# Feed-forward tiles 4 to 21: both halves of a split, normed x in one product of 512 columns

### Which function is being tuned?

```python
def rms_norm(x, g):
    y = xf * lax.rsqrt(jnp.mean(xf * xf, axis=-1, keepdims=True) + RMS_EPS)
    return y * g
...
for i in range(DEPTH):                       # DEPTH = 2
    ...
    h = h + heads @ w_out[i]
    hn = rms_norm(h, norm_ffn[i])
    gu = hn @ w_gate_up[i]                   # 1024 x (2 x 2816)
    h = h + (jax.nn.silu(gu[..., :D_FF]) * gu[..., D_FF:]) @ w_down[i]
...
mod = cs @ w_ada[l] + b_ada[l]               # second block: the modulation sums
```

### What does the change do?

From tile 4 on, gate and up products read a normalised x (gain and RS applied by VectorE in tiles 0 to 3), whose high and low parts lie so that one product takes both: 512 columns, high weights by high x into the first half of a PSUM bank, high weights by low x into the second. Low weights by high x is added to the first half as before. ScalarE then copies the second half to SBUF and VectorE adds the first, in place of the multiplication by RS. The loop starts at tile 4 instead of tile 2 on ScalarE and VectorE, so it has 8 turns per layer instead of 9; the modulation sums are divided 24 and 24 between the layers (27 and 21 before), and within a tile they follow the splits of all three weight blocks.

```diff
+UNNORMED = 4
+TURNS = (NF - 2 - UNNORMED) // 2
+ADA_FF0 = ADA_SLOTS * TURNS
...
+            def split_wide(bank, u, i, x):
+                pe.wait_ge(hi_ready, i * RING + (u + 1))
+                for k in range(KC):
+                    mm = pe.matmul(PS[:, bank, :].rearrange("p (s t) -> p s t", s=2), hi_of(u)[:, k * P:(k + 1) * P],
+                                   x[:, :, k, :], start=(k == 0), stop=(k == KC - 1), skip_group_check=True)
+                    if k == 0:
+                        mm.then_inc(split_begun, 1)
+                pe.wait_ge(units_begun, i * RING + (u + 1))
+                for k in range(KC):
+                    mm = pe.matmul(PS[:, bank, 0:T], lo_of(u)[:, k * P:(k + 1) * P], x[:, 0, k, :], start=False,
+                                   stop=(k == KC - 1), skip_group_check=True)
+                return mm
...
+                pe.wait_ge(ffn_lo, 2 * (layer + 1))
                 with pe.Fori(0, (NF - 4) // 2) as i:
...
ScalarE:
+                def gate_part(f, par):
+                    act.wait_ge(gate_ready, f + (base + 1))
+                    act.wait_ge(silu_done, f + (base - 1))
+                    act.activation(GS[:, par, :], PS[:, ff_bank(layer, 0, par), T:2 * T], ACT.Copy).then_inc(gate_half, 1)
+                def up_part(f, par):
+                    act.wait_ge(up_ready, f + (base + 1))
+                    act.wait_ge(ff_ready, f + (base - 1))
+                    act.activation(US[:, par, :], PS[:, ff_bank(layer, 1, par), T:2 * T], ACT.Copy).then_inc(up_half, 1)
...
+                with act.Fori(0, TURNS) as i:
                     for m in range(2):
+                        f = i * 2 + (m + UNNORMED)
                         split_hi(u + 3 * m, i)
-                        silu(i * 2 + (m + 2), m, True)
+                        gate_part(f, m)
+                        silu(f, m, True)
                         split_hi(u + 3 * m + 1, i)
-                        product_hi(i * 2 + (m + 2), m, True)
+                        up_part(f, m)
+                        product_hi(f, m, True)
                         split_hi(u + 3 * m + 2, i)
...
VectorE:
+                def add_gate(f, par):
+                    ve.wait_ge(gate_half, f + ((NF - UNNORMED) * layer - UNNORMED + 1))
+                    ve.tensor_tensor(GS[:, par, :], PS[:, ff_bank(layer, 0, par), 0:T], GS[:, par, :], ALU.add).then_inc(gate_scaled, 1)
+                def add_up(f, par):
+                    ve.wait_ge(up_half, f + ((NF - UNNORMED) * layer - UNNORMED + 1))
+                    ve.tensor_tensor(US[:, par, :], PS[:, ff_bank(layer, 1, par), 0:T], US[:, par, :], ALU.add).then_inc(up_scaled, 1)
+                def normed_lo(chunks):
+                    cs = slice(chunks.start, chunks.stop)
+                    ve.wait_ge(ffn_hi, KC * layer + chunks.stop)
+                    ve.tensor_tensor(FXL[:, cs, :], XN[:, cs, :], FXH[:, cs, :].bitcast(F32), ALU.subtract).then_inc(ffn_lo, 1)
...
                 def looped(u, i, m):
-                    scale_gate(i * 2 + (m + 2), m, True)
+                    f = i * 2 + (m + UNNORMED)
+                    add_gate(f, m)
                     split_lo(u + 3 * m, i)
-                    product(i * 2 + (m + 2), m, True)
-                    product_lo(i * 2 + (m + 2), m, True)
+                    add_up(f, m)
+                    product(f, m, True)
+                    product_lo(f, m, True)
                     split_lo(u + 3 * m + 1, i)
+                    split_lo(u + 3 * m + 2, i)
...
                             looped(u, i, m)
                             for a in ((0, 1) if m == 0 else (2,)):
                                 ada_sum(...)
-                            split_lo(u + 3 * m + 2, i)
```

More of the change, by code:

```diff
@@ L39 @@
 ADA_SLOTS = 3
-ADA_FF0 = ADA_SLOTS * (NF - 4) // 2
+UNNORMED = 4
+TURNS = (NF - 2 - UNNORMED) // 2
+ADA_FF0 = ADA_SLOTS * TURNS
 SPLITS = 3
@@ L248, in two_blocks @@
         FA = PR
+        FX = attn_split[:, 2:4]
+        FXH, FXL = FX[:, 0], FX[:, 1]
         late_split, = beneath("late_split", [P, 1, 2 * D])
@@ L379, in two_blocks @@
         gate_scaled, up_scaled = sem("gate_scaled"), sem("up_scaled")
+        gate_half, up_half = sem("gate_half"), sem("up_half")
+        ffn_normed, ffn_hi, ffn_lo = sem("ffn_normed"), sem("ffn_hi"), sem("ffn_lo")
         gate_ready, up_ready, silu_done, ff_ready, down_done = (
@@ L945, in early_gate_up, with gate_up @@
                             chunk_sum(7)
-                def gate_up(f, par, u, i):
+                def gate_up(f, par, u, i=None):
                     for which, (scaled, done) in enumerate(((gate_scaled, gate_ready), (up_scaled, up_ready))):
+                        bank = ff_bank(layer, which, par)
                         pe.wait_ge(scaled, f + (base - 1))
-                        mm = split_T(PS[:, ff_bank(layer, which, par), 0:T], u + which, i, XH, XL)
+                        if i is None:
+                            mm = split_T(PS[:, bank, 0:T], u + which, None, XH, XL)
+                        else:
+                            mm = split_wide(bank, u + which, i, FX)
                         mm.then_inc(done, 1)
@@ L978, in feed_forward @@
                 for m in range(2):
-                    gate_up(m + 2, m, u + 3 * m, None)
+                    gate_up(m + 2, m, u + 3 * m)
                     down(m + 1, 1 - m, u + 3 * m + 2, None)
                 u += 6
+                pe.wait_ge(ffn_lo, 2 * (layer + 1))
                 with pe.Fori(0, (NF - 4) // 2) as i:
@@ L1447, in feed_forward, with normed_hi @@
                 base = NF * layer
+                def gate_part(f, par):
[6 more added lines that the diff above has]
+                    act.activation(US[:, par, :], PS[:, ff_bank(layer, 1, par), T:2 * T], ACT.Copy).then_inc(up_half, 1)
+                def normed_hi(chunks):
+                    for c in chunks:
+                        act.wait_ge(ffn_normed, KC * layer + c + 1)
+                        act.activation(FXH[:, c, :], XN[:, c, :], ACT.Copy).then_inc(ffn_hi, 1)
                 def silu(f, par, waits):
@@ L1475, in feed_forward @@
                 product_hi(1, 1, False)
+                normed_hi(range(0, 4))
                 split_hi(u + 7)
-                u += 8
-                with act.Fori(0, (NF - 4) // 2) as i:
+                split_hi(u + 8)
+                silu(2, 0, True)
+                split_hi(u + 9)
+                product_hi(2, 0, True)
+                split_hi(u + 10)
+                normed_hi(range(4, KC))
+                split_hi(u + 11)
+                silu(3, 1, True)
+                split_hi(u + 12)
+                product_hi(3, 1, True)
+                split_hi(u + 13)
+                u += 14
+                with act.Fori(0, TURNS) as i:
                     for m in range(2):
+                        f = i * 2 + (m + UNNORMED)
                         split_hi(u + 3 * m, i)
-                        silu(i * 2 + (m + 2), m, True)
+                        gate_part(f, m)
+                        silu(f, m, True)
                         split_hi(u + 3 * m + 1, i)
-                        product_hi(i * 2 + (m + 2), m, True)
+                        up_part(f, m)
+                        product_hi(f, m, True)
                         split_hi(u + 3 * m + 2, i)
-                u += 3 * (NF - 4)
+                u += 6 * TURNS
                 for f in (NF - 2, NF - 1):
                     split_hi(u)
+                    gate_part(f, f % 2)
                     silu(f, f % 2, True)
@@ L1491, in feed_forward @@
                         chunks_hi(MEMH, MN, mem_normed, mh_ready, range(half, half + KC // 2))
+                    split_hi(u + 1)
+                    up_part(f, f % 2)
                     product_hi(f, f % 2, True)
-                    split_hi(u + 1)
                     split_hi(u + 2)
@@ L1907, in feed_forward, with scale_up @@
                 base = NF * layer
+                def add_gate(f, par):
[4 more added lines that the diff above has]
+                    ve.tensor_tensor(US[:, par, :], PS[:, ff_bank(layer, 1, par), 0:T], US[:, par, :], ALU.add).then_inc(up_scaled, 1)
+                def scale_up(f, par, waits):
+                    ve.wait_ge(up_ready, f + (base + 1))
+                    if waits:
+                        ve.wait_ge(ff_ready, f + (base - 1))
+                    ve.tensor_tensor(US[:, par, :], PS[:, ff_bank(layer, 1, par), 0:T], RS[:], ALU.mult).then_inc(up_scaled, 1)
+                def normed_lo(chunks):
+                    cs = slice(chunks.start, chunks.stop)
+                    ve.wait_ge(ffn_hi, KC * layer + chunks.stop)
+                    ve.tensor_tensor(FXL[:, cs, :], XN[:, cs, :], FXH[:, cs, :].bitcast(F32), ALU.subtract).then_inc(ffn_lo, 1)
                 def scale_gate(f, par, waits):
@@ L1915, in product @@
                 def product(f, par, waits):
[L1916 to L1919, removed]
                     ve.wait_ge(silu_done, f + (base + 1))
```

(29 more changed lines are left out.)

### Where does the old version spend its time?

How to read it: one execution, slowest core, us unless ns; L and a number is a source line. 1 busy time by engine, 2 the same in 40 slices (tenths; PEclk the granted TensorE clock), 3 DMA queues, 4 the chain that set the end, 5 groups by cost and what they waited for, 6 DMA issues and landing times.

```text
span 1517.0 us, 25497 instructions
## 1 busy us (share of the span) xinstructions
PE 1400.9 (92%) x8308; PEld 1073.1 (71%) x8308; DVE 1139.6 (75%) x2751; ACT 769.6 (51%) x1788; POOL 500.5 (33%) x600
## 2 busy tenths in 40 slices
PE   9999999999999999999999989999877788888788
PEld 8888999998889999998989964444433333333333
DVE  6667788887768888687898688777677777777764
ACT  6656544456665444466864445444444444444433
POOL 1111011111111111111110056666566666666662
PEclk9999999999999999999999999999999999998999
DMA  9999999999998999999999579999999999999997
GB/s 345 350 339 328 318 396 396 398 397 350 348 338 334 383 391 400 391 368 346 341 337 348 189 273 364 374 368 362 366 348 382 393 360 387 372 384 379 376 384 302
DMA packets 141596, 542.69 MB, mean 358 GB/s; under 512 B 22655, under 2 KB 22799, under 8 KB 128064
## 3 DMA queue, kind: packets, MB, share of 16 engines
q0 software_dynamic: 101904, 396.41, 71.2%
q1 hardware_dynamic: 39168, 142.97, 25.0%
q10 hardware_dynamic: 432, 2.19, 0.4%
HBM read 576.08 MB, written 135.27 MB: 469 GB/s over the span
## 4 chain that ended last, share of the span: by engine, by line
PE 57%; DVE 14%; DMA 9%; issue 8%; POOL 5%; ACT 4%; another core or an unknown queue 2%; POOLq 0%; DVEq 0%; ACTq 0%
PE PS L728 9%; PE PS L724 9%; PE PS L719 9%; DMA late<-expert_uv,idx 5%; PE PS L1220 5%; DVE late L2456 3%; PE PS L1257 3%; PE PS L852 3%; PE PS L961 2%; PE PS L750 2%; PE PS L965 2%; PE PS L966 2%; DVE attn L2456 2%; DMA ada<-w_ada 2%
## 5 line engine op out<-in xcount | busy, mean ns | idle before, releaser
L1323 ACT ACTIVATE early_splits<-ring 128x1024 fp32r<-128x1024 f32 x166 | 175.5, 1057 | 123.7 <-PE PS L719 96.6
L1744 DVE TENSOR_TENSOR early_splits<-ring,early_splits 128x1024 fp32r<-128x1024 f32 x166 | 202.5, 1220 | 32.9 <-ACT early_splits L1323 32.6
L1257 PE MATMUL PS<-late,wrg 128*128 128x512 f32 x288 | 150.8, 651 | 58.1 <-issue 39.8
L2456 DVE CUSTOM_DVE_ANT_0 late<-late,PS 128x1024 f32<-128x1024 f32 x126 | 153.0, 1214 | 59.6 <-DMA late<-expert_uv,idx 39.4
L1663 ACT ACTIVATE gel<-dot 128x1 f32<-128x1 f32 x256 | 51.5, 201 | 278.2 <-DVE dot L2456 157.2
L2456 DVE CUSTOM_DVE_ANT_0 attn<-attn,PS 128x1024 f32<-128x1024 f32 x125 | 151.7, 1214 | 36.3 <-DMA attn<-expert_uv,idx 18.8
L1257 PEld LDWEIGHTS PS<-late,wrg 128*128 128x128 f32 x288 | 54.2, 198 | 142.0 <-issue 113.6
L1257 PE MATMUL PS<-attn,wrg 128*128 128x512 f32 x288 | 138.5, 619 | 9.7 <-issue 7.2
L664 POOL DMA_INDIRECT attn<-expert_v,idx_v x93 | 93.8, 1008 | 106.8 <-DVE idx_v L2470 49.3
L654 POOL DMA_INDIRECT attn<-expert_u,idx x93 | 88.2, 948 | 101.3 <-DVE idx L2408 72.3
L1257 PEld LDWEIGHTS PS<-attn,wrg 128*128 128x128 f32 x288 | 57.4, 203 | 90.1 <-issue 84.9
(11 more groups left out here) (441 smaller groups left out, 3366.4 us busy)
## 6 DMA issues: line engine op xcount, KB each, us to landing
ring<-wstream SPq DMA_DIRECT2D x258, 512.0 KB, 9.1
expert_uv<-expert_u POOLq DMA_DIRECT2D x64, 1024.0 KB, 13.8
expert_uv<-expert_v POOLq DMA_DIRECT2D x64, 1024.0 KB, 15.9
ada<-w_ada POOLq DMA_DIRECT2D x32, 512.0 KB, 9.6
late<-w_ada POOLq DMA_DIRECT2D x16, 512.0 KB, 14.2
late<-wstream SPq DMA_DIRECT2D x4, 512.0 KB, 8.9
attn<-expert_u,idx POOLq DMA_INDIRECT x93
attn<-expert_v,idx_v POOLq DMA_INDIRECT x93
```

The lines of the kernel that those rows point to most:

```text
L1257: mm = pe.matmul(PS[:, 2 * (first // (8 * EXPK)) + g, :], DIAG[:, m, :], UV[m][:, D + g * 512:D + (g + 1) * 512], start=False, stop=False, ...
L1323: act.activation(hi_of(u), raw(u), ACT.Copy).then_inc(hi_ready, 1)
L1744: ve.tensor_tensor(lo_of(u), raw(u), hi_of(u).bitcast(F32), ALU.subtract).then_inc(units_begun, 1)
L2456: ve.tensor_tensor_reduce(row, row, H2N[n // 8], 1.0, 0.0, ALU.mult, ALU.add, dot[:, n % 2, k:k + 1]).then_inc(dot_ready, 1)
```

### What were the times without the change?

| | |
|---|---|
| time, median of 3 runs | 1516.42 us (1514.6 to 1697.27) |
| profiled execution, its own time | 1518.69 us |
| its span in the profile | 1517.0 us |
| granted TensorE clock, mean | 0.981 |
| busy share of the span: PE, PEld, DVE, ACT, POOL | 92%, 71%, 75%, 51%, 33% |
| PE busy from 180 to 250 us (feed-forward, layer 0) | 70.00 of 70.00 us, clock 1.00 |
| PE busy from 490 to 650 us (feed-forward, layer 1) | 160.00 of 160.00 us, clock 1.00 |
| DVE, ACT busy from 490 to 650 us | 123.44 us, 72.24 us |
| idle PE put down to another engine, 155 to 340 us | 0.3 us in all |

### What was expected?

The prediction took TensorE to bound the feed-forward: 7 to 13 us saved by wide products, less 2 to 3 us for VectorE's lag and preparing normed x, gave 1507 us, range 1498 to 1517 us.

### What happened to the run time?

The kernel now needs 1.9% more time.

The changed kernel takes 1547.92 us (median of 9 runs, 1542.98 to 1552.09) against 1518.68 us for the kernel before on the same chips: a ratio of 1.0191, with a 95% interval of 1.0172 to 1.0209. It is slower, where 1507 us was forecast. (One of the ten runs of the kernel before, 1697.27 us, fell into a slow state of the chip and does not enter the ratio.) The profiled execution took 1545.8 us, its span is 1543.9 us (before 1517.0 us).

The account below looks back on a forecast made before the run.

Parts of the forecast that it names:

- 7 to 13 us saved on TensorE: Gate and up products: 8 of 512 columns replace 16 of 256, saving 0.1 to 0.18 us in each of 72 blocks.
- 2 to 3 us given back on the other engines: Feed-forward: loss from VectorE's lag behind TensorE and preparing normed x in tiles 0 to 3, 2 to 3 us.
- a wide product: Gate and up blocks: one 512-column product takes 0.214 to 0.226 us against 0.237, sized by a later stage's f32 product.
- The round of VectorE and ScalarE: Feed-forward tile: about 8.4 us against TensorE's 8.25 to 8.4; lag of about 3 us over sixteen tiles, nearly absorbed.
- a way to slower: Feed-forward: waits make VectorE's round 8.9 us, 36 tiles cost 0.3 us more, about 1527 us; over 2% slower had chance 0.04.

### Why was the prediction wrong?

The prediction put the time at 1507 us against the 1516.42 us then measured for the kernel before, from 7 to 13 us saved on TensorE and 2 to 3 us given back on the other engines. The changed kernel took 1547.92 us, 1.9% more than before.

**The main cause was left out: GpSimd's order of issue.** The prediction counted TensorE, ScalarE and VectorE, put nothing down for GpSimd, and never asked who paces it. GpSimd works in its program's order: it loads the rows for the modulation sums as VectorE uses them up, then issues 12 copies of the expert tables, then the latent weights, then 30 more copies. With the loop starting at tile 4, and the sums divided 24 and 24 between the layers instead of 27 and 21, the sums of layer 1 run through every turn of its loop. GpSimd's last w_ada load moved from 584 to 628 us, the latent weights from 652.7 to 687.1 us, and the last copy from 797 to 839 us. TensorE paid twice. It waited 5.36 us for the last of the latent weights, and the latent products then took 8.20 us instead of 5.25 us. Later it waited 11.5 us for a weight block that needed 29.7 us to land among the copies, where 8.8 us is the median of that queue. Each wait cost more than its length: behind both the granted clock was 0.50, the lower of its two levels (1.2 GHz), from 712.2 to 715.5 us and from 859.5 to 863.5 us, and with the copies put earlier, where TensorE did not stand, it was 1.00 in the same stretches. With the 12 copies issued while GpSimd waits for the feed-forward loops and nothing else changed, the ratio to the kernel before fell from 1.0191 to 1.0057, about 20 us of the 29. With 8 copies put late in the kernel before, it rose to 1.0160. So the cause of the larger part is shown from both sides. The Trainium skill says in "DMA: Bandwidth & Descriptors", section "Issuing engines are not separate DMA queues", that transfers started by different engines run on the same 16 DMA engines and interleave. This trace agrees: from 800 to 870 us GpSimd's queue took 47.9% of the 16 engines' time and the queue of the weight blocks 50.0% in the changed kernel, 17.7% and 69.1% with the copies put earlier.

**The saving on TensorE was mis-sized.** The prediction put a wide product at 0.214 to 0.226 us, by an f32 product of 512 columns that takes two clocks a column and almost nothing on top, and took 0.1 to 0.18 us a block from that. Wide fp32r products start every 0.234 us, twice the 0.118 us of one of 256 columns. A gate block costs 2.80 us instead of 2.84 us, an up block 2.80 us instead of 2.88 us, and a tile with no wait 8.47 us instead of 8.60 us, so 36 tiles could save at most 36 x 0.13 = 4.7 us, not 7 to 13. At 2.4 GHz an fp32r product costs 0.011 to 0.013 us above one clock a column with 256 columns and 0.021 us with 512; the f32 product, with almost nothing on top, was no measure for it. The layout is not the reason: with the two halves side by side eight wide products still took 1.86 us. The Trainium skill's page "TensorE: Matmul & The Clock Gate", section "Wait — 56ns, not 53.3ns?", gives N / 2.4 GHz plus 2.5 ns between starts, which would be an estimate of 0.216 us for 512 columns. The measured 0.234 us differs, and the measurement decides; whether the data type makes the difference was not tried.

**The round of VectorE and ScalarE was seen, but taken as absorbed.** The prediction put that round at 8.4 us a tile, 7.5 us of VectorE's work and 0.8 us of waiting, just above TensorE, and let the banks absorb the lag. The work is as foreseen, but the round is 8.75 us, since VectorE waits for ScalarE's copy of half the up product, then for its own sum, then for the product's high part. In layer 0 the banks and early splits absorb it for eight tiles, which run at 8.47 us; from then on a pair of tiles takes 17.50 us instead of TensorE's 16.95 us. With the modulation sums cut to 16 columns the pair fell to 16.95 us and the feed-forwards ended 8.8 us earlier. So this round eats up the possible 4.7 us: the stretch from tile 4 to the last tile takes 0.24 us less than before in layer 0 and 0.92 us more in layer 1. The 7.2 us by which the feed-forwards end later come for the most part where nothing covers the round, behind the last tile of a layer. At the end of layer 0 TensorE waits 3.29 us for the product's high part, where it did not wait before, and then makes 15 products at a granted clock of 0.50, 0.213 us apart instead of 0.118 to 0.120 us, which costs another 1.4 us. The prediction has no term for this end. In its own terms it had a way to slower, 8.9 us a tile and 1527 us, which lay outside its range of 1498 to 1517 us; it was to come from a longer tile and not from a wait at the end of a layer. After the copies are put right, 0.57% or about 9 us remain over the kernel before; the 7.2 us of the feed-forwards are most of it.

**The place of the modulation sums was not part of the loss.** The change moved them behind the splits of all three weight blocks. Put back ahead of the down block's low part, with the copies put early, they made the kernel about 10 us slower by the ratios. An attempt to shorten the round by making the up block's low part first also made it slower, with a pair of 18.21 us. What order would bring VectorE's round under 16.95 us a pair was not found.

### What carries over to other kernels?

When a loop is moved or its turns are divided anew, list everything that is paced by it, also on an engine that computes nothing: an in-order queue behind a loop carries the delay to whatever it issues next. Price a new form of an instruction by rows of the same data type, or leave it the wide range that this asks. Where two engines hand a result to and fro, add up the round with its waits and compare it with the bounding engine's time per turn; a round that was longer by 3% was absorbed for eight of eighteen tiles here, and not further. Price the end of the loop by itself, where no next turn covers the hand-overs, and add to a wait what the products behind it cost if the granted clock has fallen in it.

### What did the hardware show that was not expected?

Fp32r products of 256 columns started 0.118 to 0.120 us apart at the granted 2.4 GHz, 0.011 to 0.013 us above one clock a column, and those of 512 columns 0.234 us apart, 0.021 us above. After the 3.29 us in which TensorE stood still at the end of layer 0, the granted clock was 0.50, the lower of its two levels (1.2 GHz), from 339.0 to 342.2 us. There the products of 256 columns started 0.213 us apart, one clock a column:

```profile
339.00:342.20 3.20, 3.20 (x15) 3.20 (x16) 3.20 (x6) 1.06 (x1) 0.00 (x0) 0.50 1.01 325
...
342.70:343.40 0.70, 0.70 (x9) 0.70 (x8) 0.70 (x4) 0.59 (x2) 0.36 (x1) 1.00 0.96 380
```

(The changed kernel by stretches: length, busy time of PE, PEld, DVE, ACT and POOL, granted clock, DMA share, GB/s.) So the surplus is no fixed time per instruction. What causes it was not tried. The waits of 5.36 and 11.46 us behind the feed-forward were followed by stretches at 0.50 too. In the run with the sums cut to 16 columns TensorE stood for 1.58 us at the end of layer 0, and the granted clock stayed at 1.00.
